# The first half of the values ahead of the first two forget gates

**Profiler page.** The page is one execution under the profiler, slowest core; times in us unless marked ns, Lnnn a source line. Parts: engine busy times, 40 slices in busy tenths (PEclk is TensorE's granted clock), DMA queues, the critical chain, the costliest instruction groups (busy, mean ns, idle before and its releaser), DMA issues.

```text
span 427.1 us, 5239 instructions; the slowest of 8 cores (421.7 to 427.1 us)
## 1 busy us (share of the span) xinstructions
PE 409.7 (96%) x1962; PEld 339.1 (79%) x1962; DVE 306.4 (72%) x334; ACT 244.2 (57%) x273; POOL 10.1 (2%) x24
## 2 busy tenths in 40 slices
PE   7799999999999999998999999999999999998994
PEld 7587888878888798886888888888878788877873
DVE  2894845546769946889798445474889998797894
ACT  3976311535558825684555135455779677677672
POOL 2000130000000001000000000000000000000000
PEclk9999999999999999999999999999999999999998
DMA  7785161355858526777475053587999999999931
GB/s 184 228 229 148 51 148 50 99 198 180 221 189 244 162 89 186 259 241 193 152 206 167 27 196 149 196 260 207 327 332 324 328 318 327 333 336 313 331 154 49
DMA packets 25000, 88.97 MB, mean 208 GB/s; under 512 B 2960, under 2 KB 3344, under 8 KB 24976
## 3 DMA queue, kind: packets, MB, share of 16 engines
q1 hardware_dynamic: 23904, 85.47, 62.9%
q0 software_dynamic: 928, 3.15, 3.4%
q10 hardware_dynamic: 144, 0.02, 0.0%
HBM read 88.10 MB, written 0.53 MB: 208 GB/s over the span
## 4 chain that ended last, share of the span: by engine, by line
PE 75%; DMA 11%; DVE 5%; ACT 4%; issue 3%; SPq 1%; ACTq 0%; DVEq 0%
PE proj L1429 11%; PE proj L1431 10%; PE proj L1433 10%; DMA late_raw<-w_stream 7%; PE proj L1378 4%; PE proj L1380 4%; PE proj L1382 4%; PE proj L1307 3%; PE proj L1308 3%; PE proj L1309 3%; PE ps_b L1471 3%; DMA raw<-x_t 3%; PE ps_b L1308 2%; PE ps_a L1308 2%; PE ps_b L1309 2%
## 5 line engine op out<-in xcount | busy, mean ns | idle before, releaser
L516 ACT CAST w_hi<-raw 128x1024 fp32r<-128x1024 f32 (+1 forms) x78 | 80.9, 1044 | 94.2 <-PE proj L1309 34.4
L783 DVE TENSOR_TENSOR w_lo<-raw,w_hi 128x1024 fp32r<-128x1024 f32 (+1 forms) x78 | 93.6, 1214 | 56.5 <-ACT w_hi L516 56.3
L783 DVE TENSOR_TENSOR late_split<-late_raw,late_split 128x1024 fp32r<-128x1024 f32 x33 | 39.8, 1217 | 0.0
L516 ACT CAST late_split<-late_raw 128x1024 fp32r<-128x1024 f32 x33 | 34.4, 1051 | 6.8 <-DMA late_raw<-w_stream 6.8
L1378 PE MATMUL proj<-h_hi,w_hi 128*128 128x512 f32 x112 | 35.5, 398 | 0.0
L1380 PE MATMUL proj<-h_lo,w_hi 128*128 128x512 f32 x112 | 34.6, 390 | 0.0
L1382 PE MATMUL proj<-h_hi,w_lo 128*128 128x512 f32 x112 | 34.5, 390 | 0.0
L1429 PE MATMUL proj<-w_hi,h_hi 128*128 128x512 f32 x96 | 30.2, 396 | 1.6 <-DVE w_lo L783 1.6
L783 DVE TENSOR_TENSOR late_split<-late_raw,w_hi 128x1024 fp32r<-128x1024 f32 x22 | 26.8, 1218 | 4.4 <-ACT w_hi L516 4.3
L1431 PE MATMUL proj<-w_lo,h_hi 128*128 128x512 f32 x96 | 29.6, 390 | 0.0
L1433 PE MATMUL proj<-w_hi,h_lo 128*128 128x512 f32 x96 | 29.6, 389 | 0.0
(11 more groups left out here) (265 smaller groups left out, 814.7 us busy)
## 6 DMA issues: line engine op xcount, KB each, us to landing
raw<-w_stream SPq DMA_DIRECT2D x97, 512.0 KB, 5.2
late_raw<-w_stream SPq DMA_DIRECT2D x55, 512.0 KB, 9.1
raw<-x_t SPq DMA_DIRECT2D x8, 512.0 KB, 5.1
raw<-w_stream SPq DMA_DIRECT2D x2, 384.0 KB, 9.8
spatial<-w_spatial POOLq DMA_DIRECT2D x1, 512.0 KB, 4.8
hgrn_g<-rows POOLq DMA_DIRECT2D x1, 512.0 KB, 7.3
mixed<-rows POOLq DMA_DIRECT2D x1, 512.0 KB, 6.4
ln_b<-rows POOLq DMA_DIRECT2D x1, 512.0 KB, 8.2
```

The source lines that it names most:

```text
L516: nc.scalar.copy(hi[:, cols], src[:, cols]).then_inc(w_hi_ready, 1)
L783: nc.vector.tensor_tensor(lo[:, rest], src[:, rest], f32(hi[:, rest]), ALU.subtract).then_inc(w_lo_ready, 1)
```

**Timings so far.**

| what | before |
|---|---|
| time, median of two runs | 450.76 us (429.95 and 471.57) |
| time of the profiled execution | 428.79 us |
| span of its slowest core (core 5) | 427.1 us |
| TensorE matmul busy | 409.7 us, 96% |
| VectorE busy | 306.4 us, 72% |
| ScalarE busy | 244.2 us, 57% |
| chain that ended last | PE 75%, DMA 11%, DVE 5%, ACT 4% |
| mean granted TensorE clock of core 5 | 0.996 |

**Task.**

```python
h = rms_norm(x, norm_mix_g)
proj = einsum('bsd,de->bse', h, w_in)                      # (1, 1024, 8192)
u, v, q, f_logit, i_val, g_out, gate_a, gate_b = split(proj)
# branch A: chunks of 128 tokens, 8 groups, causal w_s
a = gelu(u) * (einsum('gts,bnsgd->bntgd', w_s, layer_norm(gelu(v))) + b_s)
y_a = a @ w_branch_a
# branch B: gated recurrence over all tokens, 8 heads of 128
f = lb + (1 - lb) * sigmoid(f_logit)                       # forget gate
S_t = diag(f_t) S_{t-1} + (1 - f_t)^T i_t ;  o_t = S_t^T q_t * 128 ** -0.5
y_b = (rms_norm_by_head(o) * silu(g_out)) @ w_branch_b
x = x + (sigmoid(gate_a) * y_a + sigmoid(gate_b) * y_b) @ w_out
gate, up = split(rms_norm(x, norm_ffn_g) @ w_gate_up)      # 2816 each
x = x + (silu(gate) * up) @ w_down
return rms_norm(x, norm_final_g)
```

**Change tried.**

`V0` comes first, then gate 0 and gate 1 one by one, then the weave as before. The first tile of x and the first weight tile are loaded and split in halves of 512 columns, the first weight half through ScalarE's DMA queue. The small vectors go through the SyncE queue, ahead of all else. The last four tiles of x get buffers of their own. The first value step goes half by half of the tokens. The last step of `V0` finishes its banks in the order 6, 7, 4, 5, 2, 3, 1, 0, so gate 0 (banks 6, 7) and gate 1 (banks 4, 5) can follow. Gates 0 and 1 are scaled straight from PSUM; their copies to SBUF are gone. The sum of squares and the chain of the norm come behind step 1 of gate 0. Beside what the diff shows, only the semaphores and their counts change.

```diff
-UNITS = (["F0", "F1"] + [f"F{h}" for h in range(2, HEADS)] + ["V0", "q", "g", "ga", "v", "u", "gb", "V1", "wa", "wb", "wo"]
+UNITS = (["V0"] + [f"F{h}" for h in range(HEADS)] + ["q", "g", "ga", "v", "u", "gb", "V1", "wa", "wb", "wo"]
          + [f"gu{j}" for j in range(NGU)] + ["down"])
...
-    [("F01", k) for k in range(KC)]
-    + steps_of("V0")
+    steps_of("V0")
+    + steps_of("F0")
+    + steps_of("F1")
...
-LOADS = [("x", 0), ("w", 0), ("w", 1)] + [("x", _k) for _k in range(1, KC)] + [("w", _t) for _t in range(2, N_TILES)]
-STREAM = ([("x", 0), ("head", 0), ("head", 1), ("x", 1), ("w", 0), ("w", 1)] + [("x", _k) for _k in range(2, KC)]
-          + [("w", _t) for _t in range(2, N_TILES)])
+X_APART = 4
+X_SLOT = RAW_SLOTS + len(LATE_RAW)
+FIRST_SPLITS = [("w0", 0), ("x0", 0), ("x0", 1), ("x", 1), ("w0", 1), ("x", 2), ("w", 1), ("x", 3), ("x", 4), ("w", 2),
+                ("x", 5), ("x", 6), ("w", 3), ("x", 7)]
+FIRST = 4
+LOADS = [("w", 0), ("x", 0)] + [_l for _l in FIRST_SPLITS[3:] if _l[0] != "w0"] + [("w", _t) for _t in range(FIRST, N_TILES)]
+STREAM = FIRST_SPLITS[1:] + [("w", _t) for _t in range(FIRST, N_TILES)]
...
+        if kind == "x" and t >= X_APART:
+            placed[load] = (X_SLOT + t - X_APART, None, 1)
+            continue
...
-EARLY = 3
+EARLY = FIRST
...
-READ_ACT = [0, 2, 4, 6, 7]
-READ_DVE = [1, 3, 5]
+V_ENDS = [[6, 7, 4, 5, 2, 3, 1, 0], list(range(KC))]
+READ_ACT = [[7, 5, 3, 0], [0, 2, 4, 6, 7]]
+READ_DVE = [[6, 4, 2, 1], [1, 3, 5]]
...
-            if unit in ("F0", "F1"):
-                return [ps_b, proj[1]][int(unit[1])]
             if unit[0] == "F":
-                return proj[1]
+                return ps_b if unit == "F1" else proj[1]
             return proj[LATE_UNITS.index(unit) % 2 if unit in LATE_UNITS else 0]
+        def wait_ended(engine, half, c):
+            at = V_ENDS[half].index(c)
+            if at < KC - 1:
+                engine.wait_ge(v_bank_done, (KC - 1) * half + at + 1)
+            else:
+                engine.wait_ge(tiles_done, done(f"V{half}"))
...
         def _(sp):
+            sp.dma_start(vecs[:], vectors).then_inc(vec_loaded, 16)
             for kind, t in STREAM:
-                if kind == "head":
-                    sp.dma_start(raw[raw_slot(t)][:, 0:HEAD_COLS], w_stream[t, :, 0:HEAD_COLS]).then_inc(head_loaded[t], 16)
+                if kind == "x0":
+                    sp.dma_start(halved(raw[RAW_PLACE["x", 0][0]], t), halved(x_t[:, 0, :], t)).then_inc(x0_loaded[t], 16)
+                    continue
+                if kind == "w0":
+                    sp.dma_start(halved(raw[raw_slot(0)], t), halved(w_stream[0], t)).then_inc(w0_loaded[t], 16)
                     continue
...
+            def split_w0(b):
+                act.wait_ge(w0_loaded[b], 16)
+                nc.scalar.copy(halved(w_hi[hi_slot(0)], b), halved(raw[raw_slot(0)], b)).then_inc(w0_hi_ready, 1)
+            def split_x0(b):
+                act.wait_ge(x0_loaded[b], 16)
+                nc.scalar.activation(halved(h_hi[:, 0, :], b), halved(raw[RAW_PLACE["x", 0][0]], b), ACT.Copy,
+                                     scale=vecs[:, V_MIX, 0:1]).then_inc(h_hi_ready, 1)
...
-            def copy_f(h):
-                act.wait_ge(tiles_done, done(f"F{h}"))
-                nc.scalar.copy(fgt[h][:], proj_of(f"F{h}")[:]).then_inc(f_copied, 1)
+            def read_own_values():
+                act.wait_ge(inv_ready, 1)
+                nc.scalar.activation(values[:, 0, :], v_bank(0), ACT.Copy, scale=inv_tok[:, 0:1]).then_inc(v_read_act, 1)
...
-            act.dma_start(vecs[:], vectors).then_inc(vec_loaded, 16)
+            act.dma_start(halved(raw[raw_slot(0)], 0), halved(w_stream[0], 0)).then_inc(w0_loaded[0], 16)
             act.wait_ge(const_ready, 2)
             nc.scalar.activation(warm[:], zero[:], ACT.Exp)
-            for kind, t in STREAM[:KC + EARLY + 2]:
-                if (kind, t) == ("x", 0):
+            for kind, t in FIRST_SPLITS:
+                if kind == "w0":
+                    split_w0(t)
+                elif kind == "x0":
                     act.wait_ge(vec_loaded, 16)
-                if kind == "head":
-                    split_head(t)
+                    split_x0(t)
                 elif kind == "x":
                     split_x(t)
-                    if t:
-                        square_x(t - 1)
+                    square_x(t - 1)
                 else:
                     split_hi(t)
                 if (kind, t) == ("x", 1):
                     act.wait_ge(lb_step, 2)
                     nc.scalar.activation(lb_tmp[:, 1:3, :], lb_tmp[:, 1:3, :], ACT.Exp).then_inc(lb_exp, 1)
-                if (kind, t) == ("w", 2):
-                    square_x(KC - 1)
+            square_x(KC - 1)
             own0 = inv_tok[:, 0:1]
             for i, (unit, s) in enumerate(STEPS):
                 at = (unit, s)
-                if at == ("V0", 0):
-                    copy_f(1)
-                    copy_f(0)
+                if at == ("F0", 0):
+                    read_values(0)
+                elif at == ("F0", 2):
                     act.wait_ge(row_step, 1)
                     nc.scalar.activation(inv_rms[:], rms_ve[:], ACT.Abs_reciprocal_sqrt).then_inc(row_guess, 1)
...
             def scale_f(h):
+                dve.wait_ge(tiles_done, done(f"F{h}"))
                 if h < 2:
-                    dve.wait_ge(f_copied, 2)
                     dve.wait_ge(row_step, 4)
                 else:
-                    dve.wait_ge(tiles_done, done(f"F{h}"))
                     dve.wait_ge(k_turned, h - 1)
-                nc.vector.tensor_tensor(fgt[h % 2][:], (proj_of(f"F{h}") if h >= 2 else fgt[h])[:], inv_rms[:], ALU.mult
-                                        ).then_inc(f_scaled, 1)
...
             lower_bounds()
-            for kind, t in STREAM[:KC + EARLY + 2]:
-                if kind == "head":
-                    split_head(t)
+            for kind, t in FIRST_SPLITS:
+                if kind == "w0":
+                    split_w0(t)
+                elif kind == "x0":
+                    split_x0(t)
                 elif kind == "x":
                     split_x(t)
-                    if 2 <= t < KC - 1:
+                    if t > 1:
                         add_squares(t - 1)
                 else:
                     split_lo(t)
                 if (kind, t) == ("x", 3):
                     lower_bounds_end()
-                if (kind, t) == ("w", 2):
-                    add_squares(KC - 2)
-                    add_squares(KC - 1)
+            add_squares(KC - 1)
             for i, (unit, s) in enumerate(STEPS):
                 at = (unit, s)
                 ahead = STEPS[min(i + BEHIND, len(STEPS) - 1)]
-                if at == ("V0", 0):
+                if at == ("F0", 0):
+                    read_values(0)
+                elif at == ("F0", 2):
                     mean_squares()
+                elif at == ("F1", 0):
+                    scale_f(0)
                 elif at == ("q", 0):
-                    read_values(0)
+                    scale_f(1)
...
-                if at == ("V0", 1):
+                if at == ("F0", 4):
...
+                elif at == ("F1", 2):
                     forget(0)
+                elif at == ("F1", 4):
                     query_scale()
-                elif at == ("V0", 5):
+                elif at == ("F2", 0):
                     forget(1)
...
+                order = V_ENDS[half]
+                for c in order if k == KC - 1 else range(KC):
                     last = product(c, k)
-                    if k == KC - 1 and c < KC - 1:
+                    if k == KC - 1 and c != order[-1]:
                         last.then_inc(v_bank_done, 1)
-                    if half == 0 and k == 0 and c == 6:
-                        sum_squares()
                 if k % 2:
                     last.then_inc(tiles_done, 1)
+            def first_values():
+                hi, lo = w_hi[hi_slot(0)][:, 0:H], w_lo(0)[:, 0:H]
+                pe.wait_ge(w0_hi_ready, 1)
+                for b in range(2):
+                    chunks = [(c, slice(P * c, P * c + P)) for c in range(4 * b, 4 * b + 4)]
+                    pe.wait_ge(h_hi_ready, b + 1)
+                    for c, tok in chunks:
+                        nc.tensor.matmul(v_bank(c), h_hi[:, 0, tok], hi, start=True, stop=False)
+                    pe.wait_ge(w0_lo_ready, 1)
+                    for c, tok in chunks:
+                        nc.tensor.matmul(v_bank(c), h_hi[:, 0, tok], lo, start=False, stop=False)
+                    pe.wait_ge(h_lo_ready, b + 1)
+                    for c, tok in chunks:
+                        nc.tensor.matmul(v_bank(c), h_lo[:, 0, tok], hi, start=False, stop=False)
...
             def wait_free(unit):
-                after_values = {"q": (0, (0, 1)), "F2": (0, (6, 7)), "wa": (1, (0, 1)), "wb": (1, (6, 7))}
```

(115 more changed lines are left out.)

28 lines of the change are left out of this document (7 added, 21 removed).

**Forecast.** The prediction took the kernel to be bound by TensorE where the change acts, idle only at the start. Its terms, -1.6 - 2.4 + 0.8 + 0.5 = -2.7 us from 429.95 us, gave 427.2 us, range 423.5 to 431.5 us.

**Outcome.** Run time went down by 0.96%.

The changed kernel takes 425.76 us beside 429.80 us for the kernel before on the same chip (the median of ten runs, with the two of the table of before among them); the ratio is 0.9904 (95% interval 0.9885 to 0.9922), so about 4 us are gained. Two later sets on other chips, each beside the kernel before, gave 0.9945 (0.9922 to 0.9968) and 0.9930 (0.9903 to 0.9957): 2.3 and 3.0 us. The gain is real everywhere and differs by set.

The account below looks back on a forecast made before the run.

Parts of the forecast that it names:

- Start earlier by 1.6 us: At the kernel's start: with half tiles first, TensorE starts real work at about 7.3 us instead of 8.89 us, 1.6 us gained.
- Two waits of 2.4 us for x gone: Behind TensorE's start: its waits of 0.95 and 1.47 us for low parts of x go, 2.4 us gained.
- One new wait of 0.8 us, for the second weight half: First value step: the half, rounded on ScalarE behind x1 and x0's squares, is ready near 13.6 us; 0.8 us lost.
- 0.5 us lost in the weave: In the weave: gate 1's scaling and scan fall on VectorE, which also splits a tile every 2.7 us; 0.5 us lost.
- The norm chain, the strongest way to slower: Behind the values: TensorE waits for bank 0 at q and for key turns, 12 us, ending at 439 us; slower by over 2%: 0.06.
- The sum: Over the whole kernel: -1.6 - 2.4 + 0.8 + 0.5 = -2.7 us, all on the path, from 429.95 to 427.2 us.

**Why the prediction was right on the way and low on the size.**

**The main cause.** The gain comes from the new order (values ahead of the two gates) and, only in that order, from the first loads in halves. The table has the start of the first product of q (the core's own projection behind the two gates and half of the values), ahead of which all these kernels do the same work, on cores whose TensorE stayed at full clock, with the mean of these cores. For this the warm-up, the matmuls on constants that TensorE runs ahead of its first data, was lengthened from 14 to 20 products, to 26 in the new order with whole tiles. Beside it stands the kernel's time as a ratio to the kernel before on the same chip:

| | first tiles whole | first tiles in halves |
|---|---|---|
| old order | 77.8 to 78.6 us, mean 78.2; 1.0012 | 77.9 to 79.0 us, mean 78.2; 1.0017 |
| new order | 76.5 to 77.7 us, mean 76.9; 0.9985 | 75.0 to 76.2 us, mean 75.8; 0.9931. On another chip 74.9 to 75.8 us, mean 75.4; 0.9923 |

The clock fell on three of the eight cores in the profiles of the old order with halves and the new order with whole tiles; their q is left out here, while the ratio is that of the whole kernel. The intervals of the ratios are 0.002 to 0.003 to either side, so only the new order with halves is faster in time. With halves in the old order and the usual 14 warm-up products the kernel was even slower, 1.0036 (1.0009 to 1.0063). At q, halves gain nothing in the old order, the new order with whole tiles gains 1.3 us, and halves in the new order another 1.2 us. These last two kernels (76.9 and 75.8 us) ran on one chip, and so did the old and the new order with halves (78.2 and 75.4 us); the other comparisons are across chips.

In the old order the step on a tile of x takes 2.75 us, and at first tiles of x become ready more slowly: with halves alone, on one core at full clock, the products on the first three tiles began at 6.56, 12.50 and 16.07 us. An earlier start only lengthens the wait: in the kernel before, the second of them began at 12.84 us behind a start at 8.89 us. Over all cores at full clock that waited for the second tile in the old order, the product on it began at 11.9 to 13.7 us. The values' step takes 5.5 us, so one tile's work covers the next tile's arrival. With whole tiles in the new order TensorE ran 67.1 us from the first product to q without any wait. There an earlier start counts, less the new wait for the second weight half: with halves and 20 warm-up products the mean start was 7.9 us and the mean q 75.8 us, with whole tiles 9.8 and 76.9 us. What the order change brings with it (own buffers for the last tiles of x, the order in which banks finish, the dropped copies) was not tried apart.

**Start earlier by 1.6 us.** Between the slowest cores of the two profiles it was 1.91 us (8.89 and 6.98 us), on the mean of the eight cores 1.97 us. The first half of x was rounded from 6.12 us, and the warm-up, which the prediction took as the limit at 7.28 us, ended at 6.98 us. The prediction had taken that end from the core where it came latest of the eight (6.1 to 7.3 us before). On other cores TensorE still waited up to 1.4 us behind the warm-up. Right in kind, low by 0.3 us.

**Two waits of 2.4 us for x gone.** They are gone, on all eight cores. The prediction took them from one core, where they are 2.42 us together; on others they were 0 to 3.5 us. The two without such a wait ran at half clock from 10 to 15 us.

**One new wait of 0.8 us, for the second weight half.** The wait came and where it was said: behind the rounding of x1 at 10.45 us and the squares of x0 at 11.50 us. It measured 1.32 us, 0 to 1.8 us over the cores. The half was usable at 13.98 us instead of the forecast 13.6 us, as x1 came at 10.45 instead of 10.2 us and a small exponential stood ahead of the half's rounding at 12.56 us; the first step ended at 12.66 instead of 12.8 us.

**0.5 us lost in the weave.** This step failed in sign. The second gate's scan ran on VectorE inside the weave, at 82.93 us, and no wait of TensorE followed: none of 0.3 us or more is seen from 13.98 to 180 us on the slowest core. In its place a wait of 1.1 us went: on the slowest core before, TensorE's second transposition of keys waited for VectorE to finish the first keys (`k_tok`), and it now comes three steps later. On the other cores that wait had been 0 to 0.4 us.

**The norm chain, the strongest way to slower,** did not hold TensorE up: the last read of PSUM bank 0, which q needs, ended at 73.50 us and q started at 75.69 us.

**The sum.** Ahead of q -3.2 us were forecast (-1.6 - 2.4 + 0.8), and the traces of the two slowest cores show 75.69 - 79.13 = -3.44 us, so that part came out near by luck as well: errors of 0.3 and 0.5 us partly cancel, and 0.43 us in small pieces were not in the sum. Behind q +0.5 us were forecast, and the spans show +0.14 us: the 1.1 us of the keys went, and the waits behind 180 us grew from 4.5 to 5.8 us. These are of two different cores, and such waits differ by 3 us from core to core in each kernel. The two profiled executions differ by 3.3 us, the medians by 4.0 us (427.2 us forecast, 425.76 measured), and two more sets by 2.3 and 3.0 us; this scatter of some 1 us is not explained by any step.

**What was not foreseen: the clock.** In the old order a lower granted clock at the start shows little. With a longer warm-up it was full on all cores and the time stayed (1.0012), as waits for x took the place of most of it: on core 0 the first product began 0.9 us earlier, 2.1 us of waits came, and q began at 78.34 instead of 79.32 us. In the new order little hides it. In one run of the changed kernel TensorE's clock fell in the first 20 us on four cores, and they reached q at 77.5 us, the others at 74.8 to 75.5 us. Two of the four had also begun late, at 8.8 and 9.0 us, so their delay is not the clock's alone; in the new order with whole tiles the half clock by itself cost 1.5 us (68.6 instead of 67.1 us from the first product to q). The kernel's ratio in that set was 0.9945, the smallest gain. The Trainium skill, "TensorE: Matmul & The Clock Gate", section "HAM oscillation — how this bites in real kernels", says that waits between pieces of work bring the array back to the slow clock. The traces agree in part: in that run 2.57 us idle was followed by 0.80 of full clock from 10 to 15 us on one core, but in the kernel before the clock stayed full on a core that had been idle for 3.08 us behind its warm-up. That the half clock explains the spread of the gain over sets stays open: beside each other on one chip 14 and 20 warm-ups gave 0.9930 and 0.9923, and in the profile of the former no clock had fallen.

**What to carry to other kernels.**

Where inputs arrive through a pipeline, compare how long one step works on a tile with how long the next tile takes to be ready. While the step is shorter, an earlier start only lengthens the next wait; put first the work that does most per tile that arrives, and then make the first tiles small; here small tiles gained nothing at that mark in the old order and 1.2 us in the new one. Read the gain at a mark ahead of which both kernels have done the same work, on every core, as the slowest core can hide a half clock or a late load.

**What the runs showed of the hardware.**

- A core's first loads differ in time by 2 us and more in one run: with whole first tiles and 26 warm-ups the first value product started at 9.35 us on one core and at 11.78 us on another. The time is that of the slowest core, so it goes by the later ones.
- Two cores with nearly the same idle time can get different clocks: in the kernel before, core 1 stood idle for 3.08 us behind the warm-up and stayed at full clock, while core 0, idle for 2.98 us, ran from 10 to 15 us at 0.50. What decides between them is open.
- The drop of the clock can come late: on core 4 of the changed kernel TensorE waited 1.84 us, until 14.06 us, with the clock full, and then ran from 15 to 20 us at 0.66 and reached q at 77.4 us:

```profile
10.00:15.00 5.00, 3.16 (x14) 1.00 1.00 306
15.00:20.00 5.00, 5.00 (x16) 0.66 1.00 314
```

- With whole first tiles the 512 KB of x were usable 3.6 us after the 512 KB of weights on the other queue (9.76 against 6.14 us on core 0; over the eight cores x at 8.0 to 9.8 us). As two halves, the first 256 KB of x were there at 4.7 to 7.1 us in the changed kernel. Small first loads are not only split sooner, they also arrive sooner.
- Behind q the cores differ by waits for late weights, in both kernels: span less start of q was 343.8 us on core 0 and 348.1 us on core 7 after the change. TensorE's waits behind q add up to 6.0 us on core 7 and 2.9 us on core 0, and in the kernel before to 5.8 us on core 5 and 2.6 us on core 7. These are the longest from 360 us on, of core 7 after, then of core 0 (line, waited for, total us, times, longest; `late_split` is the split of late weight tiles):

```profile
PE proj L1463 <- ACT late_split L531: 1.4, 1, 1.4
PE proj L1463 <- DVE late_split L803: 1.1, 1, 1.1
...
PE proj L1463 <- ACT late_split L531: 0.7, 1, 0.7
```
